# Chunk-matrix inversion kept as 32x32 squares, in a two-block forward pass on eight cores

## The chip, the cores and the metric

One Trainium2 chip, one program on 8 of its cores. The metric is device microseconds of the slowest core, from one launch that computes the whole result. TensorE is called PE (its weight loads PEld), VectorE DVE, ScalarE ACT, GpSimd POOL; SP issues most DMAs.

## The reference, cut to what matters

Two blocks run one after the other on 256 tokens of width 1024. The first block has two layers; each mixes tokens in three ways (a convolution, a differential attention, a gated delta rule in two directions) and ends in a feed-forward part. The change is in the delta rule, in the solve with a unit triangular matrix:

```python
idx = jnp.arange(CHUNK)                      # CHUNK = 64
strict = idx[:, None] > idx[None, :]
A = jnp.where(strict, jnp.einsum("bhncd,bhnsd->bhncs", kb, kc) * decay, 0.0)
rhs = jnp.concatenate([vc * bc[..., None], kb * jnp.exp(gc)[..., None]], axis=-1)
sol = lax.linalg.triangular_solve(A, rhs, left_side=True, lower=True, unit_diagonal=True)
u, w = sol[..., :Dv], sol[..., Dv:]
```

So for each head (6), direction (2) and chunk of 64 tokens (4) the inverse of I + A is needed, 48 matrices of 64x64 in each layer. In the backward direction the triangle is the upper one.

## The kernel before, in words

All eight cores run the first block in full and the same way; the second block is split over them. In a layer (`pe_layer`, `dve_layer`, `act_layer`, `pool_layer`, `sp_layers`: one program for each engine) the order of the work is written out by hand. `layer_jobs` (from L237) lists every product that passes through one of four PSUM banks, in PE's order, with the engine that evacuates it; PE waits (`J.give`) until the product four places earlier has been read, and an evacuating engine waits (`J.take`) until its product is complete. Other dependencies are semaphores (`Sig`).

The 48 matrices stand in SBUF as 24 blocks of 128x64 (two chunks on the partitions), four groups of six: a group `g` is a direction and a token block, and a product of a group is `products` (L831 on): 6 heads x 2 chunks = 12 matmuls with 64x64 weights and 64 moving columns. The trace has two records, and two weight loads, for each fp32 matmul, so 24 for a product. The two chunks of a head use the two diagonal quarters of the array in turn.

The inverse is made in these steps, each for the four groups:

- `at`: A is transposed on PE and copied by ACT (`stack`, recorded at the helper's L1530).
- DVE masks A to its 4x4 diagonal blocks D (L1320, `DM`) and transposes them by 32x32 (L1323, `DT`). Then T = I - D and its transpose TT = I - D' are made for all groups at once (L1326, L1325).
- `d2`: PE makes D times D, ACT copies it to `D2`. `p1`: PE makes the product of I - D with D2, DVE adds it to T (`accumulate`, L1333), and transposes T to TT (`turned`, L1343).
- Four levels (`LEVELS`) then double the block: 4 to 8, 16, 32, 64. At a level DVE has masked the transposed A to the blocks below (`blocks_below`, L1338, `LT`); PE makes `y` (LT with T), ACT copies it to `Y`, PE makes `tyt` (Y with TT), DVE subtracts it from TT (L1333) and turns TT to T (L1343), except after the last level.
- After each `y` product PE runs one step of the output projection as a filler (`fill`, L820, 128x512, two records), 16 in all. After level 1 PE transposes the attention's output (`yd`, L1002). POOL scales keys and values from the point where level 0 is done (L1772).
- TT is read by the scan that follows (L890 and L915). PE enters it once the last `tyt` has been subtracted.

SP starts two loads for later (`mod_load`, L1803) when the last `tyt` has been subtracted.

Of the kernel before, what the change touches and what calls it, by code (L numbers as in the profile page):

```python
# [236 lines left out]
def layer_jobs():  # L237
# [15 lines left out]
    j += [(("kn", tb), "act") for tb in range(TB)] + [(("vn", tb), "act") for tb in range(TB)]  # L253
    j += [(("d2", g), "act") for g in range(GRP)]
    j += [(("p1", g), "dve") for g in range(GRP)]
# [108 lines left out]
def constants():  # L364
# [10 lines left out]
        "pen_b": np.where(same & (i <= j), 0.0, 1e30),  # L375
        "eye": i == j,
        "d4": (i != j) & (i // 4 == j // 4),
# [39 lines left out]

DVE_STEPS, POOL_STEPS, ACT_STEPS = 149, 21, 20

# [6 lines left out]
def plan_memory(nc, ctx, k):  # L426
# [35 lines left out]
    stack = lambda at: shaped(k.sb[:, k.free + at:k.free + at + MATS * CHUNK], MATS, CHUNK)  # L462
    k.D2 = stack(0)
    k.AT, _, k.DM, k.DT, k.EB, k.E, k.A, k.AQT = (stack(11008 + i * MATS * CHUNK) for i in range(8))
    k.LT, k.Y = k.DM, k.DT
    k.T, k.TT = k.EB, k.E
    k.prob = k.sb[:, k.free:k.free + NMAP * TB * S].rearrange("p (m q k) -> p m q k", m=NMAP, q=TB)
# [151 lines left out]
def pe_layer(k, pe, lay):  # L619
# [211 lines left out]
    def products(key, lhsT, rhs, g, fill=None):  # L831

        b = J.give(pe, key, lay)
        for h in range(GH):
            for par in range(2):
                rows = slice(par * 64, par * 64 + 64)
                r = rhs[rows, rows] if rhs is c["ident"] else rhs[rows, GH * g + h, :]
                m = pe.matmul(ps[b][rows, h * 64:h * 64 + 64], lhsT[rows, GH * g + h, :], r, start=True, stop=True)  # L838
        m.then_inc(J.filled, 1)
        if fill is not None:  # L840
            fill()
# [13 lines left out]
    for g in range(GRP):  # L855
        wait(k.D_ready, g + 1)
        products(("d2", g), k.DT, k.DM, g)
    wait(k.P0_ready)
    for g in range(GRP):
        J.evac(pe, ("d2", g), lay)  # L860
        products(("p1", g), k.TT, k.D2, g)

    for lv in range(len(LEVELS)):
        if lv == 0:
            wait(k.z_read)
            wait(k.conv_out)
        for g in range(GRP):
            wait(k.level_ready, 2 * (lv * GRP + g) + 2)
            products(("y", lv, g), k.LT, k.T, g, fill)
        for g in range(GRP):  # L870
            J.evac(pe, ("y", lv, g), lay)
            products(("tyt", lv, g), k.Y, k.TT, g)
        if lv == 1:
            wait(k.od_ready)
            pe_transpose_heads(k, pe, J, "yd", k.od, lay)
    J.evac(pe, ("tyt", len(LEVELS) - 1, GRP - 1), lay)

    wait(k.kv_scaled)
# [7 lines left out]
    def own_values(n):  # L886

        b = J.give(pe, ("v", n), lay)
        for h, dr, tb, rows in both(n):
            m = pe.matmul(ps[b][rows, h * HD:(h + 1) * HD], k.TT[rows, GH * groups().index((dr, tb)) + h, :],  # L890
                          k.vb[rows, dr, tb, h * HD:(h + 1) * HD], start=h == 0, stop=False, skip_group_check=True)
        return b, m
# [14 lines left out]
    for dr in range(2):  # L907
# [3 lines left out]
        for tb in range(TB):  # L911
            for p in range(PAIRS):
                for hp, par in ((0, 0), (1, 1), (1, 0), (0, 1)):
                    rows, h, at = slice(par * 64, par * 64 + 64), 2 * p + hp, tb * PAIRS + p
                    m = pe.matmul(ps[banks[par]][hp * 64:hp * 64 + 64, at * 64:at * 64 + 64],  # L915
                                  k.kbg[rows, dr, tb, h * HD:(h + 1) * HD], k.TT[rows, GH * groups().index((dr, tb)) + h, :],
                                  start=True, stop=True)
# [210 lines left out]
def dve_layer(k, v, sd, lay):  # L1128
# [186 lines left out]
    part = lambda M, g: M[:, GH * g:GH * g + GH, :]  # L1315

    J.evac(v, ("kk", 1), lay)
# [10 lines left out]
    wait(k.P0_ready)  # L1328

    def accumulate(key, M, g, op):  # L1330

        b = J.take(v, "dve", key, lay)
        v.tensor_tensor(part(M, g), part(M, g), shaped(ps[b][:, 0:BLOCKS], GH, CHUNK), op)\  # L1333
         .then_inc(J.read["dve"], 1)

    def blocks_below(lv, g):

        v.tensor_tensor(part(k.LT, g), part(k.AT, g), mask(LEVELS[lv]), ALU.mult).then_inc(k.level_ready.sem, 1)  # L1338

    def turned(to, key, M, g):  # L1340

        J.evac(v, key, lay)
        v.transpose(part(to, g), part(M, g)).then_inc(k.level_ready.sem, 1)  # L1343


    for g in range(GRP):
        J.evac(v, ("at", g), lay)
        J.evac(v, ("d2", g), lay)
        blocks_below(0, g)
        accumulate(("p1", g), k.T, g, ALU.add)  # L1350
        turned(k.TT, ("p1", g), k.T, g)
    last = len(LEVELS) - 1
    for lv in range(len(LEVELS)):
        if lv == 0:
            wait(k.od_sq)
            v.tensor_reduce(k.onorm[:, :], shaped(k.od2.rearrange("p a b -> p (a b)"), 12, HD), AX.X, ALU.add).then_inc(k.od_ss.sem, 1)
            wait(k.level_ready, 2 * GRP)
        if lv == 1:
# [145 lines left out]
def act_layer(k, a, lay):  # L1504
# [132 lines left out]
    wait(k.sub_ready)  # L1637
    for lv in range(len(LEVELS)):
        for g in range(GRP):
            stack(("y", lv, g), k.Y, g)  # L1640
        if lv == 1:
# [96 lines left out]
def pool_layer(k, p, lay):  # L1738
# [28 lines left out]
    J.evac(p, ("vn", 1), lay)  # L1767
    wait(k.level_ready, 4 * GRP)
    for dr in range(2):
# [1287 lines left out]
def build(nc, dram, out):  # L3057

    with ExitStack() as ctx:
# [31 lines left out]
        k.D_ready = sig("D_ready", GRP)  # L3091
        k.P0_ready = sig("P0_ready", 1)
        k.level_ready = sig("level_ready", 2 * len(LEVELS) * GRP)
        k.ET_exp = sig("ET_exp", GRP)
# [292 lines left out]
```

## Time and profile before

| what | value |
|---|---|
| runs shown | 1320.6, 1334.89, 1357.69 us (median 1334.89) |
| the profiled execution: its own time | 1316.55 us |
| its span on core 7, the slowest | 1314.7 us |
| spans of the eight cores | 1295.0 to 1314.7 us |
| PE busy over the span | 1191.1 us (91%) |
| the inversion on core 7, `at` to the last `tyt` | 146.6 to 204.2 us, and 573.8 to 631.4 us in the second layer |

A row of the timeline has the start in us, the duration of the merged piece, engine, line, operation, what is written and read, shapes, and the number of records; in brackets the idle time before it and what ended it. PE records overlap: one lasts some 220 ns from start to modelled end, while the next starts sooner, so the pace is read from the starts.

### The profile page before, as it was taken

How to read it: one execution, taken by the hardware profiler on the slowest of the kernel's cores; microseconds unless marked ns; L12 is line 12 of the kernel's file. 1: busy time of each engine (PE TensorE's matmuls, PEld its weight loads, DVE VectorE, ACT ScalarE, POOL GpSimd, SP SyncE). 2: the span in 40 equal slices, each digit the busy share in tenths (PEclk: the TensorE clock that was granted, in tenths of full speed). 3: DMA queues.
4: the chain of work that ended last, by engine and by line, in shares of the span. 5: the costliest groups of instructions: out<-in, count | busy, mean ns of one | idle time of the engine just before them, and what ended most of it. 6: DMA issues, size and time to landing. Idle time of an engine off the chain costs nothing.

```text
span 1314.7 us, 23158 instructions; the slowest of 8 cores (1295.0 to 1314.7 us)
## 1 busy us (share of the span) xinstructions
PE 1191.1 (91%) x9485; PEld 843.1 (64%) x9485; DVE 851.7 (65%) x1720; ACT 536.8 (41%) x1177; POOL 129.8 (10%) x154
## 2 busy tenths in 40 slices
PE   7999998999999999999899999999978787697875
PEld 5987766599889698776669888987542231143321
DVE  3785864598889768686558677832266653426853
ACT  3434512455555543451255556522224443103442
POOL 0000030100000100003010000000012323002331
PEclk8998999999999999999999999999999999898998
DMA  7440112899996344111299999599129999996995
GB/s 236 169 165 33 66 35 98 287 263 305 337 330 219 124 156 169 56 66 35 88 312 308 315 319 327 205 285 338 46 99 328 334 334 332 342 346 204 336 341 191
DMA packets 51992, 291.90 MB, mean 222 GB/s; under 512 B 6384, under 2 KB 6768, under 8 KB 25776
## 3 DMA queue, kind: packets, MB, share of 16 engines
q1 hardware_dynamic: 38640, 202.54, 46.7%
q0 software_dynamic: 11520, 83.89, 18.8%
q10 hardware_dynamic: 1728, 4.00, 1.0%
q8 instruction: 75, 1.23, 0.4%
q14 instruction: 29, 0.24, 0.1%
HBM read 290.28 MB, written 0.13 MB: 221 GB/s over the span
## 4 chain that ended last, share of the span: by engine, by line
PE 58%; DMA 20%; DVE 11%; ACT 6%; issue 3%; another core or an unknown queue 2%; POOL 1%; POOLq 0%; DVEq 0%; SPq 0%; ACTq 0%
DMA sb<-in_experts,sb 11%; PE banks L1018 9%; PE banks L1031 9%; DMA ring<-in_w 8%; PE banks L655 6%; PE banks L820 5%; PE banks L838 4%; PE banks L2451 2%; PE banks L581 2%; PE banks L596 2%; PE banks L2199 2%; PE banks L2161 2%; PE banks L729 2%; PE banks L741 1%
## 5 line engine op out<-in xcount | busy, mean ns | idle before, releaser
L1031 PE MATMUL banks<-ff_high,ff_hidden 128*128 128x512 f32 x512 | 171.1, 395 | 3.2 <-DVE ff_hidden L1120 3.2
L2788 DVE SCALAR_TENSOR_TENSOR sb<-sb,banks 128x1024 f32<-128x1024 f32 x80 | 97.6, 1220 | 95.6 <-DMA sb<-in_experts,sb 86.5
L1018 PE MATMUL banks<-ff_high 128*128 128x256 f32 x496 | 139.8, 282 | 1.7 <-DVE ring_r L1104 1.5
L2451 PE MATMUL banks<-sb 128*64 128x512 f32 x320 | 89.7, 640 | 55.1 <-ACT sb L2945 54.2
L1018 PE MATMUL banks<-hT_r,ff_high 128*128 128x256 f32 x496 | 139.0, 280 | 0.0
L1018 PE MATMUL banks<-ff_high,ring_r 128*128 128x256 f32 x496 | 138.9, 280 | 0.0
L1460 DVE SCALAR_TENSOR_TENSOR sb<-sb 128x1024 f32<-128x1024 f32 x112 | 132.4, 1219 | 0.0
L581 PE MATMUL banks<-sb 128*128 128x512 bf16 x388 | 110.0, 394 | 1.9 <-DVE sb L3208 1.3
L1031 PEld LDWEIGHTS banks<-ff_high,ff_hidden 128*128 128x128 f32 x512 | 96.2, 188 | 24.1 <-DVE ring_r L1108 4.1
L1104 DVE TENSOR_TENSOR ring_r<-ring,ff_high 128x1024 fp32r<-128x1024 f32 x64 | 78.3, 1223 | 47.4 <-ACT ff_high L1701 46.8
L1031 PE MATMUL banks<-ring_r,ff_hidden 128*128 128x512 f32 x256 | 100.9, 394 | 0.0
L1530 ACT ACTIVATE sb<-banks 128x384 f32<-128x384 f32 (+1 forms) x96 | 48.0, 512 | 129.1 <-PE banks L838 64.4
L1018 PEld LDWEIGHTS banks<-ff_high 128*128 128x128 f32 x496 | 93.4, 188 | 6.4 <-DVE ring_r L1104 3.9
L2996 POOL DMA_INDIRECT sb<-in_experts,sb x80 | 75.4, 943 | 202.9 <-PE banks L2451 160.4
L1018 PEld LDWEIGHTS banks<-hT_r,ff_high 128*128 128x128 f32 x496 | 93.4, 188 | 2.5
L1018 PEld LDWEIGHTS banks<-ff_high,ring_r 128*128 128x128 f32 x496 | 93.3, 188 | 0.0
L1701 ACT ACTIVATE ff_high<-ring 128x1024 fp32r<-128x1024 f32 x64 | 67.4, 1054 | 52.2 <-DMA ring<-in_w 52.2
L838 PEld LDWEIGHTS banks<-sb 64*64 64x64 f32 x2112 | 66.1, 137 | 31.9 <-DVE sb L1338 14.0
L1707 ACT ACTIVATE ff_high<-ring 128x1024 fp32r<-128x1024 f32 x64 | 67.9, 1061 | 45.5 <-DMA ring<-in_w 30.1
L1108 DVE TENSOR_TENSOR ring_r<-ring,ff_high 128x1024 fp32r<-128x1024 f32 x64 | 78.1, 1220 | 2.2 <-ACT ff_high L1707 2.1
L655 PE MATMUL banks<-sb,ring 128*128 128x256 f32 x352 | 76.8, 380 | 0.0
L838 PE MATMUL banks<-sb 64*64 64x64 f32 x2112 | 71.8, 222 | 4.8 <-DVE sb L1333 3.1
(383 smaller groups left out, 2079.1 us busy)
## 6 DMA issues: line engine op xcount, KB each, us to landing
ring<-in_w SPq DMA_DIRECT2D x128, 512.0 KB, 12.9
ring<-in_w SPq DMA_DIRECT2D x52, 1024.0 KB, 5.9
sb<-in_w_mod SPq DMA_DIRECT2D x48, 1024.0 KB, 15.2
sb<-in_w SPq DMA_DIRECT2D x23, 1024.0 KB, 19.4
sb<-in_post ACTq DMA_DIRECT2D x4, 512.0 KB, 5.5
sb<-in_ln SPq DMA_DIRECT2D x16, 128.0 KB, 7.6
sb<-in_c_rows ACTq DMA_DIRECT2D x3, 512.0 KB, 8.1
sb<-in_const SPq DMA_DIRECT2D x1, 1448.0 KB, 23.2
```

Source lines behind the costliest of these rows:

```text
L581: pe.matmul(k.psum[bank][:, :], k.zero[:, :], k.zero_row[:, :], start=True, stop=True)
L655: m = pe.matmul(to, whole[:, cols], k.hT[:, kt, :], start=kt == 0, stop=kt == KT - 1)
L838: m = pe.matmul(ps[b][rows, h * 64:h * 64 + 64], lhsT[rows, GH * g + h, :], r, start=True, stop=True)
L1018: m = pe.matmul(ps[X.banks[u]][:, 0:S], w, h[:, kt, :], start=(kt, i) == (0, 0), stop=(kt, i) == (KT - 1, 2))
L1031: m = pe.matmul(ps[4 + 2 * tb + half][:, :], g[:, t], w, start=False, stop=False, skip_group_check=True)
L1104: v.tensor_tensor(X.ring_r[u][:, 0:D], X.ring[u][:, 0:D], X.uh[u % 2].bitcast(F32), ALU.subtract).then_inc(X.u_split, 1)
L1108: v.tensor_tensor(X.ring_r[u][:, D:SLOT], X.ring[u][:, D:SLOT], X.vh[u % 2].bitcast(F32), ALU.subtract).then_inc(X.v_split, 1)
L1460: v.scalar_tensor_tensor(product, w, 1.0, k.c_rows[ctx], ALU.mult, ALU.mult, accum_out=k.mod_raw[:, lay, bass.ds(col, 1)]).then_inc(k.mod_ ...
L1707: a.activation(X.vh[u % 2], X.ring[u][:, D:SLOT], ACT.Copy).then_inc(X.v_high, 1)
L2451: m = pe.matmul(ps[ACC[1]][side(d), :], k.wcol[g % 2], v[:, D + d * HD2:D + (d + 1) * HD2], start=g == 0, stop=g == n_gathers - 1)
L2788: v.scalar_tensor_tensor(u, u, 1.0, k.banks[:, at * BANK:(at + 2) * BANK], ALU.mult, ALU.mult, accum_out=k.raw_a[:, g:g + 1]).then_inc(k.d ...
L2996: p.indirect_dma_start(k.slots[GATHER_SLOTS[b]], None, table, bass.IndirectOffsetOnAxis(k.ix32[:, part, pair:pair + 1], axis=0))\
```

## The change

T and TT are no longer stored as 128x64 blocks but as 128x32 "squares": as long as the inverse is block diagonal with blocks of 32x32, each row needs only 32 columns. 

- `products` takes the number of moving columns from its right operand, so `d2`, `p1`, `y` and `tyt` have 32 columns in place of 64; the weights stay 64x64. The number of matmuls stays (12 for a product, 44 products with `at`).
- The 4x4 blocks are inverted in Horner form, T = I - D(I - D(I - D)): `d2` is D with T = I - D, DVE makes T = I - product from the bank, `p1` is D with that T, and again T = I - product. ACT's copies of `d2` go. The start T = I - D is made by two subtractions of 32 columns (the left half and the right half of D) for each group, and PE's `d2` waits for it.
- ACT spreads each `y` (32 columns) into the 64 columns of `Y` with two activations whose scale is a column of ones and zeros, which leaves only the wanted 32x32 blocks. At the last level the two scales are swapped.
- The last level no longer subtracts from all of TT. ACT copies one half of each result block from TT (one more activation for each group) into `whole`, which lies where A was, and DVE makes the other half from TT and the last product. The scan reads `whole`.
- `level_ready` is split in `below_ready` and `turned`; two columns of constants are added; `eye` repeats with 32.

```diff
-    j += [(("d2", g), "act") for g in range(GRP)]
+    j += [(("d2", g), "dve") for g in range(GRP)]
...
-        "eye": i == j,
+        "eye": i % CHUNK % SQUARE == j % CHUNK,
...
+    cols[:, len(COLUMNS)] = np.arange(P) % CHUNK < SQUARE
+    cols[:, len(COLUMNS) + 1] = np.arange(P) % CHUNK >= SQUARE
...
-    k.T, k.TT = k.EB, k.E
+    k.T, k.TT = squares(11008 + 4 * MATS * CHUNK), squares(11008 + 5 * MATS * CHUNK)
+    k.whole = k.A
...
-                m = pe.matmul(ps[b][rows, h * 64:h * 64 + 64], lhsT[rows, GH * g + h, :], r, start=True, stop=True)
+                n = r.shape[-1]
+                m = pe.matmul(ps[b][rows, h * n:h * n + n], lhsT[rows, GH * g + h, :], r, start=True, stop=True)
...
         wait(k.D_ready, g + 1)
-        products(("d2", g), k.DT, k.DM, g)
-    wait(k.P0_ready)
+        wait(k.first_ready, g + 1)
+        products(("d2", g), k.DT, k.T, g)
     for g in range(GRP):
         J.evac(pe, ("d2", g), lay)
-        products(("p1", g), k.TT, k.D2, g)
+        products(("p1", g), k.DT, k.T, g)
...
-            wait(k.level_ready, 2 * (lv * GRP + g) + 2)
+            wait(k.below_ready, lv * GRP + g + 1)
+            if lv == 0:
+                J.evac(pe, ("p1", g), lay)
+            else:
+                wait(k.turned, lv * GRP + g + 1)
             products(("y", lv, g), k.LT, k.T, g, fill)
         for g in range(GRP):
             J.evac(pe, ("y", lv, g), lay)
+            if lv == 0:
+                wait(k.turned, g + 1)
             products(("tyt", lv, g), k.Y, k.TT, g)
...
     J.evac(pe, ("tyt", len(LEVELS) - 1, GRP - 1), lay)
+    wait(k.square_kept)
...
             v.transpose(part(k.DT, g - 1), part(k.DM, g - 1)).then_inc(k.D_ready.sem, 1)
-    wait(k.D_ready)
-    v.tensor_tensor(k.TT[:, :, :], mask("eye", MATS), k.DT[:, :, :], ALU.subtract).then_inc(k.P0_ready.sem, 1)
-    st.link(v.tensor_tensor(k.T[:, :, :], mask("eye", MATS), k.DM[:, :, :], ALU.subtract))
+            st.link(v.tensor_tensor(part(k.T, g - 1), eye, part(k.DM, g - 1)[:, :, 0:SQUARE], ALU.subtract))
+            v.tensor_tensor(part(k.T, g - 1), part(k.T, g - 1), part(k.DM, g - 1)[:, :, SQUARE:CHUNK], ALU.subtract)\
+             .then_inc(k.first_ready.sem, 1)
...
+    for g in range(GRP):
+        wait(k.first_ready, g + 1)
+        v.tensor_tensor(part(k.T, g), eye, product(("d2", g)), ALU.subtract).then_inc(J.read["dve"], 1)
     for g in range(GRP):
         J.evac(v, ("at", g), lay)
+        blocks_below(0, g)
         J.evac(v, ("d2", g), lay)
-        blocks_below(0, g)
-        accumulate(("p1", g), k.T, g, ALU.add)
-        turned(k.TT, ("p1", g), k.T, g)
+        v.tensor_tensor(part(k.T, g), eye, product(("p1", g)), ALU.subtract).then_inc(J.read["dve"], 1)
+        J.evac(v, ("p1", g), lay)
+        turn(k.TT, k.T, g)
...
-            accumulate(("tyt", lv, g), k.TT, g, ALU.subtract)
             if lv < last:
-                turned(k.T, ("tyt", lv, g), k.TT, g)
+                v.tensor_tensor(part(k.TT, g), part(k.TT, g), product(("tyt", lv, g)), ALU.subtract).then_inc(J.read["dve"], 1)
+                J.evac(v, ("tyt", lv, g), lay)
+                turn(k.T, k.TT, g)
+            else:
+                dr = groups()[g][0]
+                half, rows = (slice(0, SQUARE), k.upper_rows) if dr else (slice(SQUARE, CHUNK), k.lower_rows)
+                v.scalar_tensor_tensor(part(k.whole, g)[:, :, half], part(k.TT, g), rows, product(("tyt", lv, g)), ALU.mult, ALU.subtract)\
+                 .then_inc(J.read["dve"], 1)
...
-    for g in range(GRP):
-        stack(("d2", g), k.D2, g)
...
         for g in range(GRP):
-            stack(("y", lv, g), k.Y, g)
+            part = lambda M: M[:, GH * g:GH * g + GH, :]
+            if last:
+                J.evac(a, ("tyt", lv - 1, g), lay)
+                half, rows = (slice(SQUARE, CHUNK), k.lower_rows) if groups()[g][0] else (slice(0, SQUARE), k.upper_rows)
+                a.activation(part(k.whole)[:, :, half], part(k.TT), ACT.Copy, scale=rows).then_inc(k.square_kept.sem, 1)
+            b = J.take(a, "act", ("y", lv, g), lay)
+            y, own = shaped(ps[b][:, 0:SQUARES], GH, SQUARE), (k.lower_rows, k.upper_rows) if last else (k.upper_rows, k.lower_rows)
+            sa.done(a.activation(part(k.Y)[:, :, 0:SQUARE], y, ACT.Copy, scale=own[0]))
+            a.activation(part(k.Y)[:, :, SQUARE:CHUNK], y, ACT.Copy, scale=own[1]).then_inc(J.read["act"], 1)
```

## Rows read from the trace of the kernel before

**Rows 1.** The page: busy time by engine; the last chain, by line.

```profile
PE 1191.1 (91%) x9485; PEld 843.1 (64%) x9485; DVE 851.7 (65%) x1720; ACT 536.8 (41%) x1177; POOL 129.8 (10%) x154
...
DMA sb<-in_experts,sb 11%; PE banks L1018 9%; PE banks L1031 9%; DMA ring<-in_w 8%; PE banks L655 6%; PE banks L820 5%; PE banks L838 4%; PE banks L2451 2%; PE banks L581 2%; PE banks L596 2%; PE banks L2199 2%; PE banks L2161 2%; PE banks L729 2%; PE banks L741 1%
```

**Rows 2.** Windows, first layer: length, busy PE PEld DVE ACT POOL, clock, DMA.

```profile
154.30:157.90 3.60, 3.04 (x98) 2.93 (x99) 3.53 (x5) 2.95 (x6) 0.00 (x0) 1.00 0.00 0
157.90:168.30 10.40, 10.40 (x200) 7.10 (x202) 7.29 (x15) 1.96 (x4) 2.94 (x3) 1.00 0.01 3
...
178.80:181.60 2.80, 1.12 (x10) 0.62 (x7) 2.73 (x6) 1.08 (x2) 2.80 (x3) 1.00 0.00 0
181.60:193.60 12.00, 11.97 (x200) 7.90 (x202) 4.62 (x9) 1.97 (x4) 2.00 (x3) 0.86 0.30 91
```

**Rows 3.** Timeline of PE through the first layer's inversion.

```profile
150.97 3.01 PE L838 MATMUL banks<-sb 64*64 64x64 f32 x96
154.33 3.02 PE L838 MATMUL banks<-sb 64*64 64x64 f32 x96 [0.35 <-DVE sb L1325]
157.87 0.92 PE L838 MATMUL banks<-sb 64*64 64x64 f32 x24 [0.53 <-DVE sb L1343]
158.72 1.13 PE L820 MATMUL banks<-ring,sb 128*128 128x512 f32 x2
159.77 0.92 PE L838 MATMUL banks<-sb 64*64 64x64 f32 x24
...
165.48 3.71 PE L838 MATMUL banks<-sb 64*64 64x64 f32 x120
...
181.63 1.21 PE L838 MATMUL banks<-sb 64*64 64x64 f32 x24 [1.54 <-DVE sb L1333]
182.77 2.07 PE L820 MATMUL banks<-ring,sb 128*128 128x512 f32 x2
184.77 1.23 PE L838 MATMUL banks<-sb 64*64 64x64 f32 x24
...
204.86 0.86 PE L890 MATMUL banks<-sb 64*64 64x64 f32 x22 [0.66 <-DVE sb L1333]
```

**Rows 4.** Timeline of DVE through the first layer's inversion.

```profile
147.39 2.29 DVE L1320 TENSOR_TENSOR sb<-sb 128x384 f32<-128x384 f32 x2
149.60 0.56 DVE L1323 STREAM_TRANSPOSE sb<-sb 128x384 f32<-128x384 f32 x1
150.10 0.51 DVE L1320 TENSOR_TENSOR sb<-sb 128x384 f32<-128x384 f32 x1
...
154.19 1.75 DVE L1326 TENSOR_TENSOR sb<-sb 128x1536 f32<-128x1536 f32 x1
...
156.46 0.55 DVE L1333 TENSOR_TENSOR sb<-sb,banks 128x384 f32<-128x384 f32 x1
157.04 0.58 DVE L1343 STREAM_TRANSPOSE sb<-sb 128x384 f32<-128x384 f32 x1
...
180.13 0.89 DVE L1338 TENSOR_TENSOR sb<-sb 128x384 f32<-128x384 f32 x1
180.94 0.54 DVE L1333 TENSOR_TENSOR sb<-sb,banks 128x384 f32<-128x384 f32 x1
```

**Rows 5.** Timeline of ACT: the copy of the first `y` product.

```profile
158.88 0.49 ACT L1530 ACTIVATE sb<-banks 128x384 f32<-128x384 f32 x1 [1.60 <-PE banks L838]
```

**Rows 6.** Timeline of PE: fp32 matmuls with few and with many moving columns.

```profile
138.24 0.60 PE L798 MATMUL banks<-sb 128*128 128x128 f32 x4
138.67 1.00 PE L770 MATMUL banks<-sb 128*128 128x64 f32 x8
...
43.09 0.37 PE L670 MATMUL banks<-sb 128*128 128x6 f32 x2
43.31 0.36 PE L671 MATMUL banks<-sb 128*128 128x6 f32 x2
...
43.84 0.89 PE L679 MATMUL banks<-sb 128*64 128x6 f32 x16
```

More of the change, by code:

```diff
@@ L53 @@
 BLOCKS = GH * CHUNK
+SQUARE = CHUNK // 2
+SQUARES = GH * SQUARE
 F_FF = 4096
@@ L416 @@
 RCOLS = 153
-DVE_STEPS, POOL_STEPS, ACT_STEPS = 149, 21, 20
+DVE_STEPS, POOL_STEPS, ACT_STEPS = 152, 21, 36
 class Ctx:
@@ L454, in plan_memory @@
     k.minus_half, k.eps6, k.eps5, k.inv_d, k.inv_hd = (k.const[:, C_COL + i:C_COL + i + 1] for i in range(5))
+    k.upper_rows, k.lower_rows = (k.const[:, C_COL + len(COLUMNS) + i:C_COL + len(COLUMNS) + i + 1] for i in range(2))
     k.free = a.off
@@ L462, in plan_memory @@
     stack = lambda at: shaped(k.sb[:, k.free + at:k.free + at + MATS * CHUNK], MATS, CHUNK)
-    k.D2 = stack(0)
+    squares = lambda at: shaped(k.sb[:, k.free + at:k.free + at + MATS * SQUARE], MATS, SQUARE)
     k.AT, _, k.DM, k.DT, k.EB, k.E, k.A, k.AQT = (stack(11008 + i * MATS * CHUNK) for i in range(8))
     k.LT, k.Y = k.DM, k.DT
-    k.T, k.TT = k.EB, k.E
+    k.T, k.TT = squares(11008 + 4 * MATS * CHUNK), squares(11008 + 5 * MATS * CHUNK)
+    k.whole = k.A
     k.prob = k.sb[:, k.free:k.free + NMAP * TB * S].rearrange("p (m q k) -> p m q k", m=NMAP, q=TB)
@@ L889, in own_values @@
         for h, dr, tb, rows in both(n):
-            m = pe.matmul(ps[b][rows, h * HD:(h + 1) * HD], k.TT[rows, GH * groups().index((dr, tb)) + h, :],
+            m = pe.matmul(ps[b][rows, h * HD:(h + 1) * HD], k.whole[rows, GH * groups().index((dr, tb)) + h, :],
                           k.vb[rows, dr, tb, h * HD:(h + 1) * HD], start=h == 0, stop=False, skip_group_check=True)
@@ L915, in pe_layer @@
                     m = pe.matmul(ps[banks[par]][hp * 64:hp * 64 + 64, at * 64:at * 64 + 64],
-                                  k.kbg[rows, dr, tb, h * HD:(h + 1) * HD], k.TT[rows, GH * groups().index((dr, tb)) + h, :],
+                                  k.kbg[rows, dr, tb, h * HD:(h + 1) * HD], k.whole[rows, GH * groups().index((dr, tb)) + h, :],
                                   start=True, stop=True)
@@ L1315, in dve_layer @@
     part = lambda M, g: M[:, GH * g:GH * g + GH, :]
+    eye = bc(k.cc["eye"][:, 0:SQUARE].unsqueeze(1), GH, SQUARE)
     J.evac(v, ("kk", 1), lay)
@@ L1323, in dve_layer, with product, turn @@
             v.transpose(part(k.DT, g - 1), part(k.DM, g - 1)).then_inc(k.D_ready.sem, 1)
-    wait(k.D_ready)
-    v.tensor_tensor(k.TT[:, :, :], mask("eye", MATS), k.DT[:, :, :], ALU.subtract).then_inc(k.P0_ready.sem, 1)
-    st.link(v.tensor_tensor(k.T[:, :, :], mask("eye", MATS), k.DM[:, :, :], ALU.subtract))
-    wait(k.P0_ready)
-    def accumulate(key, M, g, op):
+            st.link(v.tensor_tensor(part(k.T, g - 1), eye, part(k.DM, g - 1)[:, :, 0:SQUARE], ALU.subtract))
+            v.tensor_tensor(part(k.T, g - 1), part(k.T, g - 1), part(k.DM, g - 1)[:, :, SQUARE:CHUNK], ALU.subtract)\
+             .then_inc(k.first_ready.sem, 1)
+    def product(key):
         b = J.take(v, "dve", key, lay)
-        v.tensor_tensor(part(M, g), part(M, g), shaped(ps[b][:, 0:BLOCKS], GH, CHUNK), op)\
-         .then_inc(J.read["dve"], 1)
+        return shaped(ps[b][:, 0:SQUARES], GH, SQUARE)
     def blocks_below(lv, g):
[L1338 to L1343, printed above, removed]
+        v.tensor_tensor(part(k.LT, g), part(k.AT, g), mask(LEVELS[lv]), ALU.mult).then_inc(k.below_ready.sem, 1)
+    def turn(to, M, g):
+        v.transpose(part(to, g), part(M, g)).then_inc(k.turned.sem, 1)
+    for g in range(GRP):
+        wait(k.first_ready, g + 1)
+        v.tensor_tensor(part(k.T, g), eye, product(("d2", g)), ALU.subtract).then_inc(J.read["dve"], 1)
     for g in range(GRP):
         J.evac(v, ("at", g), lay)
+        blocks_below(0, g)
         J.evac(v, ("d2", g), lay)
-        blocks_below(0, g)
-        accumulate(("p1", g), k.T, g, ALU.add)
-        turned(k.TT, ("p1", g), k.T, g)
+        v.tensor_tensor(part(k.T, g), eye, product(("p1", g)), ALU.subtract).then_inc(J.read["dve"], 1)
+        J.evac(v, ("p1", g), lay)
+        turn(k.TT, k.T, g)
     last = len(LEVELS) - 1
@@ L1356, in dve_layer @@
             v.tensor_reduce(k.onorm[:, :], shaped(k.od2.rearrange("p a b -> p (a b)"), 12, HD), AX.X, ALU.add).then_inc(k.od_ss.sem, 1)
-            wait(k.level_ready, 2 * GRP)
+            wait(k.turned, GRP)
         if lv == 1:
@@ L1638, in act_layer @@
     for lv in range(len(LEVELS)):
+        last = lv == len(LEVELS) - 1
         for g in range(GRP):
-            stack(("y", lv, g), k.Y, g)
+            part = lambda M: M[:, GH * g:GH * g + GH, :]
[7 more added lines that the diff above has]
+            a.activation(part(k.Y)[:, :, SQUARE:CHUNK], y, ACT.Copy, scale=own[1]).then_inc(J.read["act"], 1)
         if lv == 1:
@@ L1767, in pool_layer @@
     J.evac(p, ("vn", 1), lay)
-    wait(k.level_ready, 4 * GRP)
+    wait(k.turned, 2 * GRP)
     for dr in range(2):
@@ L3091, in build @@
         k.D_ready = sig("D_ready", GRP)
-        k.P0_ready = sig("P0_ready", 1)
-        k.level_ready = sig("level_ready", 2 * len(LEVELS) * GRP)
+        k.first_ready = sig("first_ready", GRP)
+        k.below_ready = sig("below_ready", len(LEVELS) * GRP)
+        k.turned = sig("turned", len(LEVELS) * GRP)
+        k.square_kept = sig("square_kept", GRP)
         k.ET_exp = sig("ET_exp", GRP)
```

## The prediction

> **What bounds the kernel now.** I read the page first: PE is busy 91% of the span, and on the chain that ended last the products of the inversion and their like (line 838) hold 4%, the weight stream of the feed-forward part 8% and the expert rows of the second block 11% [rows 1]. So at most some 50 us of 1315 hang on the lines that change. Next the windows, cut at the stages of the inversion: PE is busy 10.40 of 10.40 us in level 0, with DVE at 7.29 and ACT at 1.96; in `p1`, ahead of the levels, 3.04 of 3.60 us; only at the seam behind level 1 does it stand, 1.12 busy of 2.80 us, with DVE at 2.73 and POOL at 2.80 [rows 2]. The reader is to see that the levels are bound by PE, and that DVE binds only ahead of them and at that seam. Last the timelines, for the pace. A product follows another product after 0.70 us: 120 records, five products, last 3.71 us less the last record's 0.22, divided by five [rows 3]. A `y` product with its filler takes 159.77 - 157.87 = 1.90 us. A level is 4 x 1.90 + 4 x 0.70 = 10.4 us. PE's idle pieces are 0.35 us ahead of `p1`, 0.53 ahead of the first `y`, 1.54 at the seam and 0.66 ahead of the scan [rows 3]: 3.1 us in a layer. Both layers show this pattern, so every term below counts twice.
>
> **PE's products, 32 columns for 64.** This is the term that decides. The trace has no 64x64 matmul with 32 columns, so its price is bounded from both sides. If the moving columns set the pace, a product falls from 0.70 to about 0.37 us. If something else does, it stays at 0.70. The rows that separate the two: fp32 records with 128x128 weights and 128 columns follow each other at (138.67 - 138.24)/4 = 0.108 us; with only 6 columns, same weights, at (43.31 - 43.09)/2 = 0.110 us [rows 6]. A twentieth of the columns buys nothing, because each matmul brings its own weight load. With weights 64 wide and 6 columns, 16 records take 0.89 - 0.20 us (the last record's own length, estimated from the 0.22 above), 0.046 us each, although the two column halves overlap in the middle of that run [rows 6]; the present products, which alternate between two quarters all the time, have 0.70/24 = 0.029 us for a record and so 0.058 us in each quarter. Six columns are not faster than 64 there. I therefore take 0.70 us: the weights stay 64 wide, 44 products stay 44, and PE's levels stay at 10.4 us. Both ends are kept for the range.
>
> The Trainium skill has a rule for either answer. "TensorE: Matmul & The Clock Gate", section Back-to-back issue gap, gives a gap that grows with the moving columns, by which 32 columns would take about half; its section LDWEIGHTS (loading the stationary operand) prices a load by its columns, P/1.2 ns, which is 53 ns for 64. By the first the 40 changed products of a layer would be some 13 us shorter, by the second nothing moves; rows 6 side with the second.
>
> **DVE and ACT in the levels.** Halved operations are priced by size: 384 elements take 0.51 us and 1536 take 1.75 [rows 4], so 1.08 ns for an element and 0.10 us fixed; 192 elements come to 0.30 us, from a bank (0.55 at 384) to about 0.34, a 32x32 transpose (0.58) to about 0.37. Bounds: no gain at all (0.55) and a clean half. The steps from start to start are now 0.43 us for a mask (0.51 less the overlap of 0.06 to 0.08 that the transpose at 149.60, 0.56 long with the next start at 150.10, shows), 0.58 for the subtraction (156.46 to 157.04) and 0.50 for the transpose, 1.5 us for a group at a level; they become about 0.43 + 0.37 + 0.30 = 1.1 us. ACT's copy of `y`, 0.49 us [rows 5], becomes two of some 0.3 (bounds 0.25 and 0.49 each), and at the last level a third. All of it lies beside PE's 1.90 us for a group, and behind the last `y` of a level PE still has a filler and three `tyt` to do (1.06 + 3 x 0.70 = 3.2 us) before it needs that copy: 0 us. If that cover were gone it would cost 0.1 to 0.5 us a level.
>
> **Ahead of the levels.** Removed: the two stack-wide subtractions (1.75 us of DVE each [rows 4], the first of them what `p1` waited for) and ACT's four copies of `d2`, which lay under DVE's work. Added on DVE: for each group two subtractions of 192 elements, the second dependent on the first, and one from each `d2` bank. The masks and transposes start at 147.39, and the first transpose at 149.60 [rows 4]. Per group the cadence grows from 0.93 us (0.43 mask, 0.50 transpose) by 0.33 + 0.22 to 1.48 us. T = I - D is ready for the four groups at about 150.7, 152.2, 153.7 and 154.7, so PE's `d2`, now waiting for it, starts at 151.0, 152.5, 153.9 and 155.0, where it ran through from 150.97 to 153.98 [rows 3]. The new wait stands in PE's own order, and behind it are `p1` and every later product. `p1` then starts at 155.7 with no wait for DVE (each T is ready within 0.6 us of its product, and three more products lie between), ends at 158.5, and the first `y` starts there: 158.5 against 157.87, +0.6 us. DVE's next pieces, LT, T and the transposes, are at most at 161 and are first needed by `tyt` at 166: hidden. Bounds: -0.5 us (the POOL overlap in the first two masks, 2.29 us for two [rows 4], moves away) and +2.4 (subtractions as slow as 0.51 each).
>
> **The seam behind level 1.** The first `y` of level 2 needs the bank of the third `tyt`, which DVE reads at 180.94 for 0.54 us, after masks stretched to 0.89 us and more while POOL scales keys and values [rows 2, 4]. DVE's group is shorter by two halved operations (0.4 us), three of them lie in front of that read, and the level comes 0.6 later: the read ends at about 181.1 instead of 181.48. So `y` starts at about 181.3, not 181.63: the seam gives back 0.9 us. What follows it is a lowered clock: 0.86 granted over the next window [rows 2], and `y` 1.21 for 0.92, filler 2.07 for 1.13 us, next `y` 1.23 for 0.92 [rows 3]: 1.55 us that come after PE stood. With half the standing time it may not fall to the 1.2 GHz level at all; I take half of it, -0.8 us (bounds 0 and -1.55).
>
> **The end.** The last subtraction ahead of the scan is 0.34 for 0.54 us: -0.2. PE's new wait for ACT's copies of TT is over long before, as level 2 ended 10 us earlier. SP's two loads and everything behind move along.
>
> **Sum** for a layer: +0.6 - 0.9 - 0.8 - 0.2 = -1.3 us; for both -2.6. The profiled execution took 1316.55 us (span 1314.7, so 1.9 around it), below the median of the runs shown, 1334.89; they spread from 1320.6 to 1357.69. The shift is the same on either scale: 1313.9 for an execution like the profiled one, about 1332 for the median.
>
> **The rivals.** First, the moving columns do set PE's pace (the low bound above): 40 products lose 0.33 us each, 13.2 us a layer, of which DVE's chain between `tyt` and the next `y` and the front hold back some 2: -11 a layer, 1334.9 - 22 = 1313. For it: the present pace of 0.058 us per quarter would fit 64 columns as well as 64 weights. Against it: rows 6.
>
> Second, the other side: the front's new wait costs more than itself. PE would be busy 0.7 of every 1.48 us while `d2` drips in, and at the seam it was standing like that which stood ahead of the lowered clock [rows 2, 3]. If the clock falls there, the fillers of level 0 run at half pace, at the price seen behind the seam, 1.55 us for one fall, 3.1 for two; with the subtractions at 0.4 us and the seam's fall unchanged the layer is 0.6 + 0.6 + 1.55 to 3.1 - 0.9 - 0.2, about +3 us: 1341. It decides from the point where granted clock is below 1 between 151 and 162 us.
>
> Third, what the inversion gives back is waited for later: the chain has the feed-forward's weight stream with 8% [rows 1], and those loads may be paced by what all cores draw. Then nothing moves: 1335.
>
> **How the numbers follow.** Chances: forecast 0.6, first rival 0.1, second 0.2, third 0.1. The cases lie between 1313 and 1341; the runs shown spread by 1.4% on either side, which is wider than all cases but the first rival. The range, 1308 to 1352, is that spread around them. Over 2%, about what a measurement of this kernel can tell from no change, is 27 us; no case reaches it alone. Faster by it needs the first rival and a lucky median, 0.06; slower needs the second and an unlucky one, 0.05; within it 0.89.
>
> **What would show it.** Right: line of `products` with 64*64 64x32 records at 0.70 us a product; levels of 10.4 us; `d2` in four pieces with idle time between, the releaser DVE's second subtraction; first `y` near 158.5; idle at the seam under 1 us. Wrong: a `y` with filler near 1.57 us, or four `tyt` within 1.5 us (first rival); clock below 1 ahead of 162 us (second); ACT as PE's releaser inside a level (my cover was wrong).

## The result and the profile after

| | before | after |
|---|---|---|
| median of 10 executions each | 1340.84 us | 1407.12 us |
| lowest to highest | 1315.85 to 1403.95 | 1390.35 to 1428.19 |
| profiled execution: own time; span | 1316.55; 1314.7 | 1389.62; 1387.8 |
| mean granted clock, core by core | 0.965 to 0.976 | 0.903 to 0.910 |

The ratio of after to before is 1.057, with a 95% interval of 1.047 to 1.068: the change makes the kernel slower by 5.7%. The forecast was 1332 us and no change. Some executions, of every kernel here, have the cores of one die or of both at a lower granted clock (long stretches at 0.81) and are some per cent longer; they are left out of every ratio but not out of the medians, and where an experiment has few others, it is read by stages, on cores or in a layer without the 0.81, and no ratio is given.

The page after, busy time by engine, the clock by slices, and the last chain by line:

```profile
PE 1267.4 (91%) x9444; PEld 896.7 (65%) x9485; DVE 837.7 (60%) x1740; ACT 543.3 (39%) x1209; POOL 128.7 (9%) x154
...
PEclk9998755899999999895579999999999999799998
...
DMA sb<-in_experts,sb 13%; PE banks L1032 11%; PE banks L1045 11%; PE banks L845 8%; PE banks L826 6%; PE banks L661 6%; PE banks L602 4%; DMA ring<-in_w 3%; PE banks L735 2%; PE banks L2227 2%; PE banks L2479 2%; PE banks L641 2%; PE banks L2189 2%; PE banks L587 1%; PE banks L747 1%
```

PE has 76.3 us more of busy time for the same number of matmuls, in a span that is 73.1 us longer, and is 91% busy as in [rows 1]. The share of busy time says nothing here; the clock line (one digit for each fortieth of the span, in tenths of full speed) does: two holes of 5 to 8 tenths, one in each layer. On the chain, `products` (L845) goes from 4% to 8%, and the filler behind `y` (L826) from 5% to 6%. The windows of core 0, the slowest, through the first layer's inversion (columns as in [rows 2]):

```profile
150.85:155.00 4.15, 2.81 (x73) 2.51 (x72) 4.05 (x12) 3.50 (x7) 0.00 (x0) 0.95 0.00 0
155.00:161.50 6.50, 6.42 (x121) 6.45 (x122) 4.88 (x14) 0.00 (x0) 0.00 (x0) 0.50 0.01 3
161.50:180.30 18.80, 18.80 (x204) 12.53 (x204) 5.67 (x14) 2.93 (x8) 2.97 (x3) 0.50 0.01 2
...
218.30:238.60 20.30, 20.30 (x228) 13.90 (x226) 3.33 (x9) 3.96 (x11) 0.00 (x0) 0.50 0.01 2
238.60:243.40 4.80, 4.28 (x120) 4.27 (x119) 0.53 (x2) 1.36 (x3) 0.00 (x0) 0.51 0.46 135
243.40:260.00 16.60, 12.87 (x331) 11.53 (x321) 9.84 (x19) 5.72 (x9) 0.00 (x0) 0.90 0.47 154
```

The reader is to see that TensorE falls to its 1.2 GHz level (0.50) near 155 us, in the products ahead of the levels, and stays there for all four levels, with PE busy in every microsecond of them. It comes back about 243 us, when the scan, whose products have 64 columns, is running. The eight cores differ by some us in when it falls, and all show a clock of 0.50 over the whole of 161 to 236 us and 635 to 700 us. The timeline of PE on core 0:

```profile
150.85 0.89 PE L845 MATMUL banks<-sb 64*64 64x32 f32 x24
152.38 0.89 PE L845 MATMUL banks<-sb 64*64 64x32 f32 x24 [0.63 <-issue]
153.96 9.01 PE L845 MATMUL banks<-sb 64*64 64x32 f32 x168 [0.70 <-DVE sb L1338]
162.90 2.07 PE L826 MATMUL banks<-ring,sb 128*128 128x512 f32 x2
164.91 1.49 PE L845 MATMUL banks<-sb 64*64 64x32 f32 x24
...
168.33 1.49 PE L845 MATMUL banks<-sb 64*64 64x32 f32 x24
...
175.19 6.61 PE L845 MATMUL banks<-sb 64*64 64x32 f32 x120
...
239.13 1.44 PE L904 MATMUL banks<-sb 64*64 64x64 f32 x22 [0.52 <-DVE sb L1388]
```

`d2` drips in as forecast, with two pauses of 0.63 and 0.70 us; then a product takes (6.61 - 0.22)/5 = 1.28 us where it took 0.70, `y` with its filler 168.33 - 164.91 = 3.42 where they took 1.90 [rows 3], and a level 4 x 3.42 + 4 x 1.28 = 18.8 where it took 10.4. From the first `d2` to the scan: 239.13 - 150.85 = 88.3 us, before, on core 7, 53.9 [rows 3]; in the second layer 619.73 to 706.69 is 87.0, before 578.17 to 632.04 is 53.9. The two differences are 67.5 of the 73.1 us; part of the rest is the scan's first products, which still run at 1.2 GHz (1.44 for 0.86 us).

DVE's operations have the sizes that were forecast, in the timelines of DVE and of ACT:

```profile
150.33 0.36 DVE L1340 TENSOR_TENSOR sb<-sb 128x192 f32<-128x192 f32 x1
...
157.96 0.35 DVE L1364 TENSOR_TENSOR sb<-sb,banks 128x192 f32<-128x192 f32 x1 [0.46 <-PE banks L845]
158.35 0.38 DVE L1354 STREAM_TRANSPOSE sb<-sb 128x192 f32<-128x192 f32 x1
```

```profile
163.07 0.42 ACT L1667 ACTIVATE sb<-banks,sb 128x192 f32<-128x192 f32 x1 [8.69 <-PE banks L845]
163.39 0.41 ACT L1668 ACTIVATE sb<-banks,sb 128x192 f32<-128x192 f32 x1
```

### The profile page after: what moved, and what is told of

Its sections match the earlier page's. It is cut to its first block, busy times and chain, and to the rows that moved or that the text cites. A ratio compares the mean times of both kernels' runs of the same rounds, so it can differ in the third digit from the quotient of the medians.

```text
span 1387.8 us, 23175 instructions; the slowest of 8 cores (1369.3 to 1387.8 us)
## 1 busy us (share of the span) xinstructions
PE 1267.4 (91%) x9444; PEld 896.7 (65%) x9485; DVE 837.7 (60%) x1740; ACT 543.3 (39%) x1209; POOL 128.7 (9%) x154
## 4 chain that ended last, share of the span: by engine, by line
PE 67%; DMA 18%; DVE 8%; issue 3%; ACT 3%; POOL 1%; POOLq 0%; DVEq 0%; SPq 0%; ACTq 0%
DMA sb<-in_experts,sb 13%; PE banks L1032 11%; PE banks L1045 11%; PE banks L845 8%; PE banks L826 6%; PE banks L661 6%; PE banks L602 4%; DMA ring<-in_w 3%; PE banks L735 2%; PE banks L2227 2%; PE banks L2479 2%; PE banks L641 2%; PE banks L2189 2%; PE banks L587 1%; PE banks L747 1%
## 5 line engine op out<-in xcount | busy, mean ns | idle before, releaser
L845 PEld LDWEIGHTS banks<-sb 64*64 64x64 f32 x2112 | 106.9, 205 | 52.8 <-issue 40.6
L845 PE MATMUL banks<-sb 64*64 64x32 f32 (+1 forms) x2112 | 112.6, 279 | 3.0 <-issue 1.5
L587 PE MATMUL banks<-sb 128*128 128x512 bf16 x349 | 103.4, 402 | 5.5 <-issue 2.2
L826 PE MATMUL banks<-ring,sb 128*128 128x512 f32 x128 | 98.3, 898 | 2.2 <-DVE sb L1448 2.2
```

Of the source, the lines that this page charges most:

```text
L587: pe.matmul(k.psum[bank][:, :], k.zero[:, :], k.zero_row[:, :], start=True, stop=True)
L826: m = pe.matmul(ps[4 + 2 * tb + half][:, :], k.hT[:, kt, tb * P:(tb + 1) * P], k.ring[STREAM.ring("mix", 14 + kt // 2)][:, d:d + 512], sta ...
L845: m = pe.matmul(ps[b][rows, h * n:h * n + n], lhsT[rows, GH * g + h, :], r, start=True, stop=True)
```

## The experiments

The question after this reading: does the clock fall, and stay down, because PE now stands between the `d2` products, because a product has 32 columns, or because of both? The first four kernels cross the two. "Wide" means that a product streams the same 32 columns twice, so 64 in all, and that its second half is never read: the waits, DVE and ACT stay those of the changed kernel.

**All products wide** (kernel e1).

```diff
+WIDE = ('d2', 'p1', 'y', 'tyt')
...
+                if key[0] in WIDE:
+                    r = r.unsqueeze(1).to_broadcast([64, 2, SQUARE])
+                n = CHUNK if key[0] in WIDE else r.shape[-1]
```

> The changed kernel, but each matmul of d2, p1, y and tyt streams 64 moving columns: its 32 columns twice, the second half of the output unused. Theory C (a stream of products with 32 moving columns keeps the clock down, and 64 columns bring it back within a few us, as they do at 243 us of the changed kernel's trace): the clock is down for less than 10 us in each inversion, a product takes 0.70 us at the full clock, and the time is that of the kernel before, 0.995 to 1.00 of it. Theory G (the standing time between the d2 products brings the clock down and it stays down whatever follows): the gaps of about 0.7 us in d2 are still there, the clock stays down for some 85 us in each layer and the time stays near 1.05.

Measured: 1334.58 us against 1337.6 for before, ratio 1.001 (0.994 to 1.008). With the same waits and the same pauses the clock stays at 1.00 through both inversions on cores 2 to 5, and no core falls to 0.50 in one. Windows of core 4:

```profile
157.00:200.00 43.00, 42.85 (x816) 29.27 (x811) 19.94 (x48) 14.24 (x38) 14.25 (x15) 1.00 0.08 27
```

So with 64 columns nothing is left of the loss, although the waits, DVE's and ACT's work are those of the changed kernel: they cost nothing by themselves. Whether the pauses are needed beside the 32 columns, this kernel can't tell.

**Only the front wide** (e2: `WIDE = ('d2', 'p1')`).

> Only d2 and p1 stream 64 columns (twice their 32); y and tyt stay at 32. Theory C: the levels alone hold the clock down once it falls, so 1.2 GHz through the levels in both layers on nearly all cores, ratio 1.04 to 1.06; the fall itself may come some us later, with the first y or tyt. A variant of C, in which only the products without filler (d2, p1) matter: clock up, ratio 1.00. Theory G: as the changed kernel, 1.05.

Measured: 1332.01 us, ratio 1.004 (0.996 to 1.012). No fall in an inversion, though all four levels run with 32 columns. Timeline of PE and windows on core 4, second layer:

```profile
566.00 0.92 PE L856 MATMUL banks<-sb 64*64 64x64 f32 x24
567.52 0.91 PE L856 MATMUL banks<-sb 64*64 64x64 f32 x24 [0.61 <-issue]
...
570.23 4.39 PE L856 MATMUL banks<-sb 64*64 64x64 f32 x144 [0.21 <-issue]
...
581.22 3.69 PE L856 MATMUL banks<-sb 64*64 64x32 f32 x120
...
595.57 0.89 PE L856 MATMUL banks<-sb 64*64 64x32 f32 x24 [0.26 <-DVE sb L1393]
...
616.87 1.34 PE L915 MATMUL banks<-sb 64*64 64x64 f32 x22 [0.52 <-DVE sb L1399]
```

```profile
571.00:616.00 45.00, 44.74 (x901) 31.70 (x899) 22.30 (x54) 14.25 (x38) 14.25 (x15) 1.00 0.08 27
```

The pause of 0.61 us, and one of 0.67 ahead of the third `d2`, are those of the changed kernel, and cost no clock. (The 1.34 us of the last row belong to a fall that starts at 617.0, with the scan.) This is also the changed kernel at full clock, and so the place to read the forecast's steps: a 32-column product takes (3.69 - 0.22)/5 = 0.69 us, the seam stands 0.26 us, and first `d2` to scan takes 50.9 us, 3.0 less than the 53.9 of core 7 before. But core 7 is one of the cores on which the clock falls behind the seam before the change, as it does in 5 of the 16 inversions of that profile (8 cores, 2 layers). In the other 11 PE stands the same 1.54 us, the clock stays up, and the stretch takes 52.3 us or a little less. Timeline of PE and windows of the kernel before on core 0:

```profile
149.32 3.01 PE L838 MATMUL banks<-sb 64*64 64x64 f32 x96
...
201.66 0.86 PE L890 MATMUL banks<-sb 64*64 64x64 f32 x22 [0.66 <-DVE sb L1333]
```

```profile
161.00:200.00 39.00, 37.29 (x702) 25.28 (x704) 22.27 (x40) 7.94 (x16) 14.21 (x15) 1.00 0.10 29
```

That is 201.66 - 149.32 = 52.3 us. So at full clock the change gives 1.5 us a layer where the kernel before had no fall, and 3.0 where it had one.

**Only the levels wide** (e3: `WIDE = ('y', 'tyt')`).

> Only y and tyt stream 64 columns; d2 and p1 stay at 32, with their gaps. Theory C: the clock may fall in d2 and p1 but is back in level 0, at most 10 us at 1.2 GHz, ratio 1.00 to 1.01. Theory G: 1.2 GHz for some 85 us in each layer, ratio 1.05.

Measured: 1336.91 us, ratio 0.999 (0.991 to 1.008). The clock falls in the front, as after the change, but comes back within level 0. Timeline of PE on core 0:

```profile
153.29 9.22 PE L856 MATMUL banks<-sb 64*64 64x32 f32 x168 [0.70 <-DVE sb L1349]
162.45 2.07 PE L835 MATMUL banks<-ring,sb 128*128 128x512 f32 x2
164.45 1.55 PE L856 MATMUL banks<-sb 64*64 64x64 f32 x24
165.93 1.46 PE L835 MATMUL banks<-ring,sb 128*128 128x512 f32 x2
167.32 0.92 PE L856 MATMUL banks<-sb 64*64 64x64 f32 x24
```

The filler goes from 2.07 through 1.46 us and `y` from 1.55 to 0.92: two wide `y` in, the clock is back, 6.8 to 13.7 us after it fell, over all cores and both layers.

**Narrow front, but no pause** (e4: four zero products of 512 columns ahead of each `d2`, in the changed kernel).

```diff
         wait(k.D_ready, g + 1)
+        pe_warm(k, pe, WARM_BANK, 4)
         wait(k.first_ready, g + 1)
```

> The changed kernel, 32 columns everywhere, with four bf16 zero products of 512 columns (0.21 us each at full clock) ahead of each d2, so that PE does not stand there. Theory G: no fall, levels at the full clock, ratio 1.00 to 1.01. Theory C: the clock falls all the same, a little later, once the narrow products run alone, and stays down until the scan: ratio 1.04 to 1.06.

Measured: no fall to 0.50 in the inversion on any core in either layer; the clock is 1.00 all through it, but for cores 6 and 7 in the second layer, whose front runs at 0.81. The four executions took 1343.49 to 1454.84 us and give no ratio; in the profiled one the cores 0 to 5 have spans of 1297 to 1321 us. Timeline of PE and windows on core 0:

```profile
152.62 1.04 PE L587 MATMUL banks<-sb 128*128 128x512 bf16 x4
```

```profile
158.00:200.00 42.00, 41.74 (x808) 29.00 (x804) 21.20 (x51) 14.14 (x38) 14.25 (x15) 1.00 0.09 28
```

Narrow `d2` and `p1` do no harm when PE has work between them. Still, the zero products also add columns. A second form takes them from between the products: **one wait for all four T, behind 20 zero products, then `d2`, `p1` and the first `y` without a pause** (e9).

```diff
-        wait(k.D_ready, g + 1)
-        wait(k.first_ready, g + 1)
+        if g == 0:
+            pe_warm(k, pe, WARM_BANK, 20)
+            wait(k.first_ready, GRP)
```

> The changed kernel with 32 columns everywhere, but PE waits once, ahead of the first d2, for all four starts T = I - D, and spends that wait on twenty bf16 zero products; then the eight narrow products of d2 and p1 come without standing between. If narrow products alone let the clock fall: it falls in p1 or level 0 and stays at 1.2 GHz to the scan, ratio 1.05. If it takes standing time between them: no fall before the scan, ratio 1.00 to 1.01, as e2's narrow levels kept the full clock.

Measured: no fall ahead of the scan on any core; 1341.77 us in one execution, 1336.23 for before. The first layer's front runs at 0.81 on all cores, so the second is read, where the clock is 1.00. Timeline of PE and windows on core 0:

```profile
605.34 4.48 PE L587 MATMUL banks<-sb 128*128 128x512 bf16 x20
609.75 6.49 PE L845 MATMUL banks<-sb 64*64 64x32 f32 x216
616.17 1.12 PE L826 MATMUL banks<-ring,sb 128*128 128x512 f32 x2
```

```profile
609.60:658.00 48.40, 48.12 (x1000) 34.82 (x998) 23.50 (x57) 14.26 (x38) 14.26 (x15) 1.00 0.08 25
```

Nine narrow products in a row, with nothing between them, take (6.49 - 0.22)/9 = 0.70 us each, and the first filler has its full-clock length. The 20 zero products ahead of them stay, so what they do for the clock isn't separated; from the first `d2` to the first filler only narrow products run.

**What keeps the clock down.** The cause of the fall is now held apart from its length: in kernels whose front is wide, PE is made to stand ahead of level 0, by ten repeats of DVE's first mask. e5 is this with all products wide, e6 with narrow levels.

```diff
+        for _ in range(10 if g == 0 else 0):
+            st.link(v.tensor_tensor(part(k.LT, g), part(k.AT, g), mask(LEVELS[0]), ALU.mult))
```

> e1 (64 moving columns everywhere) with ten repeats of DVE's first level mask, so that PE must stand for about 4 us ahead of level 0 in each layer. Theory H (two conditions: a stretch of standing or thin work lets the clock fall, and products with 32 moving columns then cannot bring it back, while ones with 64 do): the clock falls ahead of level 0 and is back within about 10 us; each layer is longer by the 4 us and some 3 us of slow work. Rival (a fall at this place always lasts): 1.2 GHz through the levels, some 35 us more in each layer.

> e2 (d2 and p1 with 64 columns, y and tyt with 32) with the same ten repeats. Theory H: the fall ahead of level 0 now lasts through all four levels into the scan, about 85 us, in each layer, though e2 without the standing kept the full clock; levels of 18.8 us in place of 10.4. Rival (the products' columns do not matter, only d2 and p1 do): as e5, back within 10 us.

Measured: PE stands 4.58 us in both (4.18 in the first layer of e6, where the clock was at 0.81 on all cores ahead of it), and the clock falls in both. Windows of e5 on core 4, first layer:

```profile
156.50:160.90 4.40, 0.04 (x2) 0.07 (x3) 4.16 (x9) 0.00 (x0) 0.00 (x0) 0.70 0.00 0
160.90:165.00 4.10, 4.10 (x38) 2.48 (x40) 4.00 (x11) 0.73 (x2) 0.00 (x0) 0.50 0.01 4
165.00:204.00 39.00, 38.84 (x720) 26.18 (x718) 16.02 (x39) 13.52 (x36) 14.26 (x15) 1.00 0.10 29
```

and of e6 on core 5, second layer:

```profile
631.00:639.00 8.00, 6.83 (x197) 6.20 (x194) 7.43 (x20) 3.88 (x8) 0.00 (x0) 1.00 0.01 2
639.00:643.60 4.60, 0.04 (x2) 0.07 (x3) 4.36 (x9) 0.00 (x0) 0.00 (x0) 0.72 0.00 0
643.60:720.00 76.40, 76.40 (x794) 50.86 (x796) 20.67 (x51) 14.25 (x38) 13.26 (x15) 0.50 0.05 15
```

With 64 columns the clock is down for 3.4 to 6.8 us in all; with 32 it is down for 82 to 85 us, on all eight cores and in both layers. Spans: 1300.7 to 1317.4 us on e5's cores 0, 1, 4 and 5, 1394.8 to 1429.9 on the eight of e6. The two kernels differ in the columns of the levels alone.

**Which of the level's products does it?** Changed kernel, with only `y` wide (e7) and only `tyt` wide (e8).

> The changed kernel (front with 32 columns, where the clock falls) with 64 columns in y alone. If the mean over a level counts: the clock comes back, later than in e3, within 20 us. If the four tyt in a row are what holds it down: it stays down to the scan. With fillers between the y products I expect it to come back.

> The changed kernel with 64 columns in tyt alone. The four tyt of level 0, the first stretch of wide products, would bring the clock back, about 15 us after the fall, if one such stretch suffices; if it takes a longer one, it stays down to the scan.

Measured: with `y` wide the clock is back 6.8 to 13.7 us after the fall, within level 0 (1385.23 us, before 1384.51 beside it; no ratio comes of it, and only the stage is read: from 0.81 in the first layer, from 1.00 on cores 0 to 5 in the second). With `tyt` wide it is back after 17 to 24 us, which is when the first four `tyt` run; on core 0 they start at 194.59 and the clock is back at 195.2 (1350.89 us, one execution). Timeline of PE in e8 on core 0, and its windows:

```profile
194.59 3.97 PE L856 MATMUL banks<-sb 64*64 64x64 f32 x120
```

```profile
178.20:195.30 17.10, 17.10 (x174) 10.83 (x172) 5.05 (x12) 2.92 (x8) 2.97 (x3) 0.50 0.00 1
195.30:230.00 34.70, 34.43 (x694) 24.49 (x690) 16.43 (x39) 11.31 (x30) 11.31 (x12) 1.00 0.10 33
```

Either wide product brings the clock back; it is not a property of `y` or of `tyt`.

**Can the squares be used better?** If the weights set the pace, a 32x32 block needs weights of 32 rows and 32 columns only, and two such matmuls in place of one (t1; `d2`, `p1` and the first three levels, in which ACT then copies `y` once). t2 is t1 with four zero products ahead of each `d2`.

```diff
+                    for half in range(2):
+                        rows = slice(par * 64 + half * 32, par * 64 + half * 32 + 32)
+                        cols = slice(0, SQUARE) if key[0] == "tyt" else slice(half * 32, half * 32 + 32)
+                        m = pe.matmul(ps[b][rows, h * n:h * n + n], lhsT[rows, GH * g + h, cols], rhs[rows, GH * g + h, :], start=True, stop=True)
```

> A step beyond the change: d2, p1 and the y and tyt of the first three levels use 32x32 weights, two for each chunk and head, since the matrices are block diagonal there; ACT copies y once. Twice as many matmuls, each with half the weight columns, on four strips of the array. If the weight load sets the pace: a product at full clock takes 0.35 us in place of 0.70 and a level 7.6 us in place of 10.4; if the issue of 48 records does: 0.7 to 0.9 us, no gain. The front is the changed kernel's, with gaps, so I expect the clock to fall and stay down in both layers: ratio about 1.02 to 1.04.

> t1 with four bf16 zero products ahead of each d2, as in e4. If these keep the clock up through the front and the levels hold it: 32x32 weights save 3 x 2.8 us in each layer, ratio 0.98 to 0.99. If the levels, with even less work in the array, let the clock fall: ratio 1.01 to 1.03.

Measured: 1358.37 us, ratio 1.012 (1.001 to 1.023), and 1362.07, ratio 1.017 (1.011 to 1.024). Timeline of PE in t1 on core 0:

```profile
163.54 0.62 PE L849 MATMUL banks<-sb 32*32 32x32 f32 x48
164.09 1.12 PE L826 MATMUL banks<-ring,sb 128*128 128x512 f32 x2
165.14 1.67 PE L849 MATMUL banks<-sb 32*32 32x32 f32 x149
168.52 1.09 PE L849 MATMUL banks<-sb 32*32 32x32 f32 x91 [1.71 <-issue]
```

`y` with filler shrinks to 165.14 - 163.54 = 1.60 us, but PE stands again and again with no releaser but its own issue, eight pieces of up to 1.7 us on core 0 between 150 and 200 us, one of 2.9 on core 4, and the clock falls several times in a layer, for 3.4 to 24 us. It does so in t2 too. Why PE's issue stands there stays open.

**The best of these again** (e2, five rounds).

> The kernel of e2 once more, in five rounds, to see whether the change with a full clock is worth anything. On cores whose clock is at its two levels only, e2 takes 50.9 us from the first d2 to the scan where the kernel before took 53.9 (no fall and 0.26 us of standing behind level 1): 3 us a layer, 6 in all, ratio 0.995 to 0.996. Rival: those 6 us are waited for in the weight stream of the feed-forward part, ratio 1.000. An interval of half a per cent may not part the two.

Measured: 1335.07 us (1306.97 to 1397.04, 13 executions) against 1340.05 for before (17 executions), too widely spread for an interval, and with e2's own ratio of 1.004 nothing can be told from no change. The spans in its profile are 1289.0 to 1307.3 us, before 1295.0 to 1314.7; from first `d2` to scan it takes the 50.9 us of e2. The expectation's 3 us a layer hold only against the cores of before on which the clock falls behind the seam; against the others it is 1.5. No kernel here is shown to beat before.

## Why the prediction was wrong, step by step

- **PE's products, "I therefore take 0.70 us".** Right at full clock: 0.69 us in e2, and 0.89 for a piece of 24 records. The first rival is dead. Of the two rules of the Trainium skill that the prediction sets against each other, the halving comes from the formula in "TensorE: Matmul & The Clock Gate", section Back-to-back issue gap; the table in that section has the same 60 cycles or so for any 1 to 64 columns, which the 0.69 us for 32 and the 0.70 for 64 bear out. What the step left out is the clock: with the same waits, 64 columns (e1) keep it and 32 lose it.
- **DVE and ACT in the levels.** Right in size: 0.31 to 0.36 us and 0.38 for the transpose. ACT's pair starts 0.32 us apart (0.3 was taken; each lasts 0.42); no idle piece inside the levels quoted names ACT. "0 us" holds.
- **Ahead of the levels, +0.6.** `d2` starts at 150.85, 152.38 and 153.96, where 151.0, 152.5 and 153.9 stood. At full clock (e2) the first `y` starts at 570.23 + 5 x 0.70 = 573.7, 7.7 us behind the first `d2` where it was 6.9: +0.8. Right.
- **The seam, -0.9 and -0.8 for the clock behind it.** It stands 0.26 us in place of 1.54, so the first term is -1.3; the prediction's own figures, three groups shorter by 0.4 us each, give 1.2 and not 0.9. In e2 no lowered clock follows: against core 7, the core that the prediction read, that is the full 1.55, a bound of the forecast, and against a core on which the clock didn't fall before it is nothing. At full clock the layer gives 3.0 us or 1.5, where 1.3 was taken: right in sign. That 1.3 lies near 1.5 is luck in part, as it holds half of a fall that 11 of the 16 inversions never had; without it the forecast's terms come to 0.5.
- **The second rival, +3 us, chance 0.2.** This is the step that failed. The sum of the forecast puts nothing for a fall of the clock in the front, and the rival that has one has the wrong price. Where the clock falls came out as the rival says (below 1 between 151 and 162 us). Why it falls was half of it: the rival puts it down to PE's standing alone, and the same standing between 64-column products costs no clock (e1, e2). The price was far off: "at the price seen behind the seam, 1.55 us for one fall, 3.1 for two". That fall had been followed by 64-column products, and the length of it was carried over to a stretch that has none. (The rival's own terms come to 1.65 to 3.2 us a layer, and it took the top.) Measured: 4 x (18.8 - 10.4) = 33.6 us in the levels of a layer, twenty times the term, less the 1.5 to 3 us that the change gives at full clock, plus the front and the scan's start. With the right length the rival is 1332 + 2 x 34 = 1400, near the 1407 measured.
- **The chances.** The range was made from the spread of the runs, on the ground that all cases were smaller. A case whose cost was bounded from one row of 1.55 us, in a kernel whose every product changed its form, had no upper end worked out: "the clock stays down through the levels" could have been priced from [rows 3], where a filler takes 2.07 us at the one level and 1.13 at the other.
- **"At most some 50 us of 1315 hang on the lines that change".** This bound counts the products alone. A lower clock makes the fillers between them longer too (2.07 for 1.13 us), and the inversions lost 67.5 us.
- **The third rival** stays untested: the changed kernel gives nothing back, and the 67.5 us lost in the inversions reach its end. In e2 and e10, which do give something back, 1.5 to 3 us a layer are less than the spread.

Two conditions are shown. The fall in the front needs narrow `d2` and `p1` and the pauses between them (take away the one: e1, e2; the other: e4, and e9 behind its zero products). Its length needs narrow levels (give back 64 columns: e3, e5; narrow with another cause of the fall: e6, 82 to 85 us). At full clock the narrow levels hold it, in e2, e4 and e9. What in the chip makes the difference between 32 and 64 columns isn't shown by a run.

The Trainium skill, page "TensorE: Matmul & The Clock Gate", section What's actually happening, says that a monitor sets the clock by how busy PE has been of late. The trace does not bear this out if busy is read as the profile's PE column: core 0 was busy for 75.00 of 75.00 us from 161 to 236 us, and the clock stayed at 0.50. The measurement decides.

## What to carry to other kernels

As this kernel shows, a cut of moving columns that leaves the pace alone can still cost the clock. Before one narrows a run of small matmuls, ask where PE stands ahead of it or within it, and price the case in which the clock falls there and stays down until the next wide work: the whole run at half clock. When a mean busy share doesn't move and the time does, read the granted clock in windows first; and don't carry the length of a fall from one mix of matmuls to another. Read the stage on all cores before and after: a stretch taken from the slowest core alone can hold a fall that most cores don't have, as the seam of core 7 does here.

## What the runs showed of the hardware that was not expected

- At 1.2 GHz a 64x64 product with 32 columns takes 1.28/12 = 0.107 us for each of the 12 records in its quarter of the array, at 2.4 GHz 0.70/12 = 0.058. The Trainium skill, same page, section LDWEIGHTS (loading the stationary operand), prices a load at P/1.2 ns, P its columns; the estimate from it for 64 columns is 53 ns. The 0.058 us at full clock are near it, and at half clock the measured 0.107 decides: the whole product slows with the clock.
- The lower clock can last while PE never stands: 75 us on core 0 here. In the changed kernel it ends in the scan, and in e3, e5, e7 and e8 in the first level, where the 64-column products run.
- Pauses of 0.6 to 0.7 us between 64-column products (e2) cost no clock; the like between 32-column products (0.63 and 0.70 us, the changed kernel) do.
- 32x32 weights with 32 columns are issued at (1.67 - 0.22)/149 = 0.010 us a record, but with idle pieces of up to 2.9 us (t1, core 4) that no other engine ends.
